# Prefix sums of the mLSTM state as three fp32r products by half chunks, and the S5 half of the output projection made among the steps of the cell

## The chip, the cores and the metric

The kernel runs on all 8 cores of one Trainium2 chip, as one program on each core. The metric is the device time in microseconds (us) of the slowest core. The sequence of 2048 tokens is cut into 8 pieces of 256. Each core computes its own 256 tokens and a halo of 128 before them (three tiles of 128 tokens, `NT = 3`), and goes itself through the tokens ahead of these to get the recurrent states it starts from. No core waits for another.

## The reference, cut to what matters

Two layers: an S5/mLSTM layer and a sliding-window attention layer. The change touches the end of the first. The mLSTM carries a state over chunks of 128 tokens, and the layer ends in one projection of both halves:

```python
# mlstm_cell, one chunk of 128 tokens
w_k = jnp.exp(w_log - m_new[..., None])
decay = jnp.exp(b_last + m_st - m_new)
c_new = decay[..., None, None] * c_st + jnp.einsum('bhs,bhsd,bhse->bhde', w_k, kc, vc)
n_new = decay[..., None] * n_st + jnp.einsum('bhs,bhsd->bhd', w_k, kc)
...
h = rmsnorm(o * h, norm_g) + skip.astype(F32).reshape(M_HEADS, M_HEAD_DIM) * heads(xc)
...
# s5_mlstm_layer
return jnp.concatenate([y_s5, y_m], axis=-1) @ w_out.astype(F32)
# the trunk: x = x + gate * layer(...)
```

`w_out` has 2048 rows and 1024 columns. Its first 1024 rows meet `y_s5`, the other 1024 meet `y_m`.

## The kernel before, in words

The stages follow one another, with a barrier of all engines between them. The four that matter:

- **mix** makes the S5 output `m.ys` and the queries, keys, values and gates of the core's own tokens.
- **prefix_state** gives the state at the start of the own tokens. For 13 chunks `c` of 128 tokens (`PC = 13`) SP loads two 512 KB pieces, `m_d` and `xc_d`, each in rows of 512 bytes, double buffered: the loads of chunk `c + 2` are issued after the third and the fourth `turn` of chunk `c`. TensorE turns each piece in two halves by four transposes (`turn`, L2114, a ring of three PSUM banks `turned`). ScalarE weighs the x half into `xw` (L2042), VectorE copies the m half into `mt` (L2079). `outer` (L2124) adds the product of 128x256 of each head and half to four PSUM banks, in plain fp32, for which TensorE shows two instructions per product; a product with a column of ones (L2129) keeps the row sums. The order on TensorE is `turn`, `outer` of one head, `turn`, `outer`, four times a chunk. VectorE also adds up pieces of 384 KB of `ada_w` (L1724), which GpSimd loads (L1716), two in flight. Behind the chunks the sums are multiplied by the weights of keys and values (L2153, L2165).
- **cell** goes over 3 tiles x 4 heads = 12 units `i`. On TensorE unit `i` is `first(i)` (L2372, L2374, L2381) and then `second(i - 1)` (L2392, L2393, L2397). ScalarE scales keys and the state's product, squares, normalizes and multiplies by the skip weights (`skip`, L2251). VectorE masks (`weigh`, L2285), updates the state (`state`, L2294), makes the output (L2303 to L2311), adds an `ada_w` piece (L1724) and blends the finished tile (`blend`, L2333, L2337) out of the transposed `O`, which has two PSUM banks. The last tile is turned and blended after all units. TensorE has two waits on it: for the state and for the output of the unit before.
- **join** is the output projection. For each of 16 row blocks `k` of `w_out`, TensorE makes 3 tiles x 2 column halves x 3 fp32r products of 128x512 (`split3`, L144 to L146: high x high, high x low, low x high). Ahead of the loop it sums the `ada_w` columns (L2561). ScalarE rounds `y_of(k)` to the high part (L2494) and VectorE makes the low part (L2537), in a ring of 4. VectorE makes the rotary tables at `k == 8` (`angle_tables`, L2508 to L2519). After the last block each of 6 results is multiplied by the gate and added to `x` (L2549, L2551).

**Slabs.** Weights come as slabs of 512 KB, in one order through the whole kernel: SP loads a slab into one of 4 raw buffers (`load`, L1647), ScalarE rounds it (`round`, L1659), VectorE makes the rest (`rest`, L1666), into one of 6 pairs of parts. `load(i)` waits for `rest(i - 4)`. `round(i)` waits for the load and for the use of slab `i - 6`. Each engine takes its instructions in program order, so whatever stands behind a waiting instruction waits too. `OUT_SLAB` is the first slab of `w_out`, `KV_SLAB = OUT_SLAB + 16` the first of the next layer.

## Time and profile before

| what | value |
|---|---|
| median of 3 runs | 1249.47 us (1248.4 to 1328.83) |
| profiled execution, its own time | 1243.86 us |
| span of its slowest core (core 5) | 1242.1 us, mean granted clock 0.917 |
| the other cores | 1221.8 to 1238.7 us |
| median of die 0 and of die 1 | 1229.8 and 1230.1 us |
| TensorE matmul busy, VectorE, ScalarE | 85%, 60%, 37% of the span |
| prefix_state on core 5 | about 764 to 898 us |
| cell | about 901 to 974 us |
| join | about 974 to 1055 us |

A time is from the span's start, on core 5. The granted clock is a share of TensorE's full 2.4 GHz, so 0.50 is 1.2 GHz. A busy TensorE is not one at its peak: its instructions overlap, so the distance between starts says more than the duration. The end of a wait is put down to what was released last.

### The profile page before, as it was taken

Reading aid. Unit: us, or ns where it says so; the run is one execution under the profiler, and the core shown is the slowest. Engines: PE = TensorE matmul, PEld = TensorE weight load, DVE = VectorE, ACT = ScalarE, POOL = GpSimd, SP = SyncE. Lnnn points to the kernel's source line nnn. Section 1 sums busy time; section 2 is a strip of 40 time slices with the busy share of each in tenths; the row PEclk is TensorE's granted clock in tenths of the full one; section 3 lists DMA queues with packets and bytes.
Section 4 is the critical chain, followed back from the end, with each engine's and each line's share of the span. In section 5 each row is a group of like instructions: output and inputs, shape, how many; then the busy total and the mean of one; then the engine's idle time right before and its main releaser. Section 6 shows DMA issues by size and latency. Waiting matters only on the chain. (4 is left out here: it accounts for less than half of the span.)

```text
span 1242.1 us, 16091 instructions; the slowest of 8 cores (1221.8 to 1242.1 us)
## 1 busy us (share of the span) xinstructions
PE 1051.8 (85%) x5637; PEld 830.3 (67%) x5637; DVE 742.4 (60%) x1429; ACT 458.2 (37%) x954; POOL 369.0 (30%) x537
## 2 busy tenths in 40 slices
PE   2579998999998999999984878788886698799677
PEld 1257888888886777777763866556764576696455
DVE  6666565675674777877774883333157454446574
ACT  3467451223221323233323373232234241661462
POOL 0300012245664777777762201111021000000130
PEclk9789998999998999999995989998878699799679
DMA  7950624345446555665535767998082231362002
GB/s 241 336 173 26 134 88 129 106 140 159 135 139 175 158 170 172 176 175 164 155 117 180 246 167 182 236 249 165 3 179 82 92 104 49 110 197 51 1 17 85
DMA packets 184095, 175.81 MB, mean 142 GB/s; under 512 B 58264, under 2 KB 151824, under 8 KB 182864
## 3 DMA queue, kind: packets, MB, share of 16 engines
q1 hardware_dynamic: 142912, 117.62, 35.0%
q10 hardware_dynamic: 36560, 39.74, 9.7%
q0 software_dynamic: 4544, 17.44, 5.6%
q8 instruction: 45, 0.74, 0.3%
q14 instruction: 34, 0.28, 0.1%
HBM read 133.25 MB, written 41.51 MB: 141 GB/s over the span
## 5 line engine op out<-in xcount | busy, mean ns | idle before, releaser
L1002 PE MATMUL pg<-hT,w_hl 128*128 128x512 f32 (+1 forms) x384 | 150.6, 392 | 12.8 <-DVE hT L878 8.3
L1004 PE MATMUL pg<-hT,w_hl 128*128 128x512 f32 (+1 forms) x384 | 145.3, 378 | 0.0
L1003 PE MATMUL pg<-hT,w_hl 128*128 128x512 f32 (+1 forms) x384 | 145.2, 378 | 0.0
L1666 DVE TENSOR_TENSOR slab_parts<-slab_raw,slab_parts 128x1024 fp32r<-128x1024 f32 (+1 forms) x80 | 74.4, 955 | 79.3 <-ACT slab_parts L1659 79.2
L1115 PE MATMUL p_bank<-hT,w_hl 128*128 128x512 f32 x256 | 104.5, 408 | 3.1 <-PEq L609 3.1
L1116 PE MATMUL p_bank<-hT,w_hl 128*128 128x512 f32 x256 | 101.0, 394 | 0.0
L1117 PE MATMUL p_bank<-hT,w_hl 128*128 128x512 f32 x256 | 100.6, 393 | 0.0
L1659 ACT CAST slab_parts<-slab_raw 128x1024 fp32r<-128x1024 f32 (+1 forms) x80 | 64.9, 838 | 80.6 <-PE j_out L146 46.4
L883 DVE TENSOR_TENSOR w_hl<-w_raw,w_hl 128x512 fp32r<-128x512 f32 x50 | 40.9, 841 | 88.6 <-ACT w_hl L677 88.1
L1716 POOL DMA_DIRECT2D ada_and_rows<-in_ada_w x64 | 33.1, 523 | 203.8 <-DVE ada_and_rows L1724 146.0
L1002 PEld LDWEIGHTS pg<-hT,w_hl 128*128 128x128 f32 x384 | 73.8, 192 | 28.4 <-issue 12.6
L1004 PEld LDWEIGHTS pg<-hT,w_hl 128*128 128x128 f32 x384 | 73.8, 192 | 10.7
L1003 PEld LDWEIGHTS pg<-hT,w_hl 128*128 128x128 f32 x384 | 74.0, 193 | 8.9
L1374 DVE SCALAR_TENSOR_TENSOR s_region<-m_blk,cols,s_region 128x512 f32<-128x512 f32 x96 | 71.7, 748 | 2.3
L1115 PEld LDWEIGHTS p_bank<-hT,w_hl 128*128 128x128 f32 x256 | 48.7, 190 | 24.7 <-issue 15.3
L2124 PE MATMUL pf_sum<-pf_m_rows,pf_x_rows 128*128 128x256 f32 x208 | 56.6, 399 | 0.0
L1117 PEld LDWEIGHTS p_bank<-hT,w_hl 128*128 128x128 f32 x256 | 48.7, 190 | 10.6
L2899 POOL TENSOR_TENSOR b_scores<-b_scores,b_stat 128x1024 f32<-128x1024 f32 x8 | 15.1, 1893 | 134.6 <-DVE b_stat L2965 134.6
L1116 PEld LDWEIGHTS p_bank<-hT,w_hl 128*128 128x128 f32 x256 | 48.8, 191 | 9.1
L1343 DVE TENSOR_TENSOR s_region<-p_bank,s_region 128x512 f32<-128x512 f32 x32 | 22.1, 691 | 54.6 <-PE p_bank L1435 44.7
L1240 ACT COPY m_blk<-p_bank 128x512 f32<-128x512 f32 x32 | 18.8, 587 | 88.1 <-PE p_bank L1422 67.9
L2042 ACT ACTIVATE pf_x_rows<-pf_turned,pf_weight 128x256 f32<-128x256 f32 x52 | 21.8, 471 | 73.9 <-PE pf_turned L2114 70.2
(545 smaller groups left out, 2535.8 us busy)
## 6 DMA issues: line engine op xcount, KB each, us to landing
w_raw<-in_ev_w_in SPq DMA_DIRECT2D x50, 256.0 KB, 4.0
ada_and_rows<-in_ada_w POOLq DMA_DIRECT2D x64, 192.0 KB, 7.3
arena<-in_ada_w SPq DMA_DIRECT2D x8, 1024.0 KB, 17.2
u_d<-stage ACTq DMA_DIRECT2D x32, 256.0 KB, 2.8
s5w_d<-gate_sums ACTq DMA_DIRECT2D x32, 256.0 KB, 2.9
s_region<-u_d SPq DMA_DIRECT2D x64, 128.0 KB
s_wt<-s5w_d SPq DMA_DIRECT2D x32, 256.0 KB
m_d<-m_blk ACTq DMA_DIRECT2D x32, 256.0 KB, 4.3
```

The costliest lines, as they stand in the source:

```text
L883: tt(whl[n % 2][:, 1, k], raw[:, k], whl[n % 2][:, 0, k].bitcast(F32), ALU.subtract).then_inc(w_lo, 1)
L1002: nc.tensor.matmul(out, w[:, 0, k, :], x[:, 0, k, :], start=(k == 0), stop=False)
L1003: nc.tensor.matmul(out, w[:, 0, k, :], x[:, 1, k, :], start=False, stop=False)
L1004: last = nc.tensor.matmul(out, w[:, 1, k, :], x[:, 0, k, :], start=False, stop=(k == KC - 1))
L1115: nc.tensor.matmul(out, w(0, k), x(0, k), start=(k == 0), stop=False)
L1116: nc.tensor.matmul(out, w(0, k), x(1, k), start=False, stop=False)
L1117: last = nc.tensor.matmul(out, w(1, k), x(0, k), start=False, stop=(k == n - 1))
L1374: ins = stt(out=acc[s % 2], in0=mb[b][:, j:j + BT], scalar=m.cols[:, w:w + 1], in1=acc[s % 2], op0=ALU.mult, op1=ALU.add)
L1659: last = self.nc.scalar.copy(to(self.part[i % self.PARTS][:, 0]), of(self.raw[i % self.RAW][:]))
L1666: last = self.nc.vector.tensor_tensor(to(p[:, 1]), of(self.raw[i % self.RAW][:]), to(p[:, 0]).bitcast(F32), ALU.subtract)
L1716: pool.dma_start(piece_parts(m, i)[0][h * NS:(h + 1) * NS], rows[i // 2, i % 2, h]).then_inc(m.aw_in[i % 2], 16)
L2124: last = mm(sums[h][:, e * HD:(e + 1) * HD], x, mt[c % 2][:, h * HD:(h + 1) * HD], start=(c == 0 and e == 0), **ends)
```

## The change

**Prefix.** The product of `outer` becomes three fp32r products, high x high, high x low, low x high, as `split3` has them. `xw` and `mt` now hold both parts of one half chunk, one buffer for each half. ScalarE makes the high part of the m half as well as of the x half; VectorE makes both low parts out of the PSUM bank: a subtraction, and two multiply-subtracts of 256 columns. TensorE turns both pieces of half chunk `u` and then takes `outer` of half chunk `u - 1`. The row sums are two fp32r products of 512 columns per half chunk.

**Cell and join.** The 8 row blocks of `w_out` that meet `y_s5` leave the join. Their slabs are cut otherwise: slab `4n + j` holds column half `n` and the row blocks `2j` and `2j + 1`. In the cell `s5_quarter` makes one quarter (6 products of 128x512) of one of 6 results (tile `t`, half `n`) in a PSUM bank `W`, which `O` gives up. There are 24 quarters: one after each `second`, one more after `first(i)` for `i` in 2, 4, 6, 7, 8, 9, 10, and five among the turns at the end. ScalarE makes the high parts of `m.ys` (`high`), VectorE the low ones (`low`, two per unit for the first four units), ScalarE copies a finished `W` out (`evacuate`), and TensorE waits for that before the next result. Slabs `OUT_SLAB + 6` to `+ 11` are rounded in the cell, those up to `+ 9` in units 7 to 10 and the last two at its end. `O` is one bank, so a tile is turned and blended by halves, each half waiting for the one before. The `xc` and `z` pieces of tiles 1 and 2 are loaded into `o_own` and `v_own` of the tile before, when it is done. `skip` of the last tile stands behind `normalize` of the last tile, and slabs up to `+ 11` are loaded.

The join loads slabs `+ 12` to `+ 15` behind `x` and the positions, and runs 8 blocks. In block `k` ScalarE and VectorE make the parts of `ym` and then round slab `OUT_SLAB + 12 + k`. The tables stand at `k == 3`, the copy of the gate row at `k == 2`. `fold` multiplies the S5 result by the gate and adds it to `x`, in blocks 5 to 7.

The diff, cut to its core:

```diff
-    out += [[(whole, rows(a["ev_w_out"][0], k))] for k in range(2 * KC)]
+    out += [[(lambda t: t[:].rearrange("p (k n) -> p k n", k=2),
+              a["ev_w_out"][0].rearrange("(j k p) (h n) -> j h p k n", k=2, p=P, h=2)[j, n])] for n in range(2) for j in range(KC // 2)]
+    out += [[(whole, rows(a["ev_w_out"][0], k))] for k in range(KC, 2 * KC)]
...
@@ prefix_state, scalar
+                        u = 2 * c + half
+                        act.wait_ge(t_done, 2 * u + 1)
+                        if u >= 2:
+                            act.wait_ge(outer_done, u - 1)
+                        nc.scalar.copy(mt[half][:, 0], turned[2 * u % RING][:]).then_inc(m_high, 1)
+                        act.wait_ge(t_done, 2 * u + 2)
...
@@ prefix_state, vector
-                        nc.vector.tensor_copy(mt[c % 2][:, half * 512:(half + 1) * 512], turned[(4 * c + 2 * half) % RING][:]).then_inc(m_copied, 1)
+                        v.wait_ge(m_high, u + 1)
+                        tt(mt[half][:, 1], turned[2 * u % RING][:], mt[half][:, 0].bitcast(F32), ALU.subtract).then_inc(m_low, 1)
+                        v.wait_ge(x_high, u + 1)
+                        for h in range(2):
...
+                            last = nc.vector.scalar_tensor_tensor(out=xw[half][:, 1, cols], in0=turned[(2 * u + 1) % RING][:, cols],
...
@@ prefix_state, tensor
+                    for h in range(2):
+                        for e in range(2):
+                            at = h * HD + e * P
+                            for q, (x, y) in enumerate(((0, 0), (0, 1), (1, 0))):
+                                last = mm(sums[2 * half + h][:, e * HD:(e + 1) * HD], xw[half][:, x, at:at + P], mt[half][:, y, h * HD:(h + 1) * HD],
...
+                for u in range(2 * PC + 1):
+                    if u < 2 * PC:
+                        turn(u // 2, u % 2 * 2)
+                        turn(u // 2, u % 2 * 2 + 1)
+                    if u:
+                        outer(*divmod(u - 1, 2))
...
@@ cell, scalar
+                    for p in range(quarters_by(max(i - 1, 0)) // 4, quarters_by(i) // 4):
+                        evacuate(p)
...
-                    if h == 3:
-                        skip(c)
+                    if h == 3 and c != 1:
+                        skip(c // 2)
+                    if 7 <= i <= 10:
+                        slabs.round(act, OUT_SLAB + i - 1)
                 for h in range(MH - 2, MH):
                     square(LAST, h)
                 root(LAST)
+                for p in range(quarters_by(UNITS - 1) // 4, 2 * NT - 1):
+                    evacuate(p)
                 normalize(LAST)
+                skip(LAST)
+                evacuate(2 * NT - 1)
+                for i in range(10, 12):
+                    slabs.round(act, OUT_SLAB + i)
...
@@ cell, tensor
+                def s5_quarter():
+
+                    p, j = divmod(made[0], 4)
+                    made[0] += 1
+                    n, t = divmod(p, NT)
+                    w = slabs.ready(pe, OUT_SLAB + 4 * n + j)
+                    if p == 0:
+                        pe.wait_ge(y_lo, 2 * j + 2)
+                    elif j == 0:
+                        pe.wait_ge(part_read, p)
...
+                turn(LAST - 1, 0)
+                s5_quarter()
+                s5_quarter()
+                turn(LAST - 1, 1)
+                for _ in range(IN_TAIL - 2):
+                    s5_quarter()
+                for half in range(2):
+                    turn(LAST, half)
...
@@ join, sync
-                slabs.load_to(sp, OUT_SLAB + 12)
+                slabs.load_to(sp, KV_SLAB)
@@ join, scalar
+                for k in range(KC):
+                    if k == 5:
                         act.wait_ge(angles, 1)
...
+                    nc.scalar.copy(part[k % RING][:, 0], m.ym[:, k]).then_inc(y_hi, 1)
+                    slabs.round(act, OUT_SLAB + 12 + k)
@@ join, vector
+                    slabs.rest(v, OUT_SLAB + 12 + k)
+                    if k == 5:
+                        v.wait_ge(gate_in, 16)
+                        v.wait_ge(x_in, 16 * NT)
+                    if k >= 5:
+                        fold(2 * k - 10)
+                        fold(2 * k - 9)
```

## Rows read from the trace of the kernel before

**Rows 1.** Stretches of core 5: busy time of each engine, clock, DMA share, GB/s.
```profile
776.00:856.00 80.00, 65.22 (x324) 44.71 (x324) 30.08 (x36) 23.72 (x53) 13.47 (x26) 0.91 1.10 239
...
901.00:974.00 73.00, 46.55 (x200) 36.80 (x200) 46.54 (x140) 29.54 (x88) 10.34 (x20) 0.76 0.47 110
...
980.00:1056.00 76.00, 70.14 (x289) 55.56 (x288) 35.29 (x56) 21.17 (x32) 0.48 (x3) 0.95 0.31 93
```

**Rows 2.** The same view, a stretch inside the join at full clock.
```profile
986.00:1010.00 24.00, 24.00 (x105) 19.22 (x104) 9.55 (x11) 8.93 (x13) 0.00 (x0) 1.00 0.36 111
```

**Rows 3.** Waits of TensorE's weight loads in the prefix: us in total, times, longest.
```profile
PEld pf_turned L2114 <- DMA pf_m_in<-m_d: 12.5, 6, 3.8
PEld pf_turned L2114 <- DMA pf_x_in<-xc_d: 10.7, 9, 2.4
```

**Rows 4.** Waits of VectorE in the prefix.
```profile
DVE ada_and_rows L1724 <- DMA ada_and_rows<-in_ada_w: 15.5, 6, 5.7
```

**Rows 5.** Timeline of the prefix on TensorE: start us, us, instructions, wait before.
```profile
770.61 0.60 PE L2114 MATMUL pf_turned<-ident,pf_m_in 128*128 128x128 f32 x4
...
771.91 0.60 PE L2114 MATMUL pf_turned<-ident,pf_x_in 128*128 128x128 f32 x4
...
773.30 1.03 PE L2129 MATMUL pf_nsum<-pf_x_rows,ones 128*1 128x512 f32 x4
...
863.38 0.66 PE L2114 MATMUL pf_turned<-ident,pf_x_in 128*128 128x128 f32 x4 [0.58 <-DMA pf_x_in<-xc_d]
...
872.04 1.03 PE L2129 MATMUL pf_nsum<-pf_x_rows,ones 128*1 128x512 f32 x4
```

**Rows 6.** Timeline of a later stage: nine fp32r products of 128x256.
```profile
1075.83 1.23 PE L2820 MATMUL a_bank<-slab_parts,a_hT 128*128 128x256 f32 x9
```

**Rows 7.** Timeline of the cell on TensorE.
```profile
908.12 0.38 PE L2372 MATMUL xp_ks<-ident,q_and_k 128*128 128x128 f32 x2
...
909.65 0.60 PE L2392 MATMUL xp_c<-v_and_o,x_kw 128*128 128x257 f32 x2
...
910.95 0.38 PE L2372 MATMUL xp_ks<-ident,q_and_k 128*128 128x128 f32 x2
...
924.25 1.20 PE L2392 MATMUL xp_c<-v_and_o,x_kw 128*128 128x257 f32 x2 [4.49 <-DVE c_state L2294]
...
957.41 0.91 PE L2397 MATMUL xp_aa<-v_and_o,x_st 128*128 128x257 f32 x2 [2.75 <-DVE x_ha L2303]
...
968.97 1.94 PE L2407 MATMUL xp_o<-ident,x_hs 128*128 128x128 f32 x8 [7.24 <-ACT x_hs L2245]
```

**Rows 8.** Timeline of the cell on VectorE.
```profile
912.32 0.86 DVE L2294 SCALAR_TENSOR_TENSOR c_state<-c_state,decay,xp_c 128x257 f32<-128x257 f32 x2
...
915.68 0.86 DVE L2294 SCALAR_TENSOR_TENSOR c_state<-c_state,decay,xp_c 128x257 f32<-128x257 f32 x2
...
922.10 1.02 DVE L1724 SCALAR_TENSOR_TENSOR ada_and_rows<-ada_and_rows,c_silu 128x768 f32<-128x768 f32 x1 [4.12 <-DMA ada_and_rows<-in_ada_w]
...
972.39 1.22 DVE L2337 TENSOR_TENSOR q_and_k<-q_and_k,x_mz 128x1024 f32<-128x1024 f32 x1
```

**Rows 9.** Timeline of the cell on ScalarE: the skip weights of one tile.
```profile
960.75 2.43 ACT L2251 ACTIVATE x_xc<-x_xc,cols 128x128 f32<-128x128 f32 x8
```

**Rows 10.** DMA issues in the join: KB each, median us from issue to landing.
```profile
ada_and_rows<-in_x SPq DMA_DIRECT2D x3, 512.0 KB, 4.5
```

**Rows 11.** Timeline of the join on ScalarE: one slab rounded.
```profile
990.86 1.05 ACT L1659 CAST slab_parts<-slab_raw 128x1024 fp32r<-128x1024 f32 x1 [2.75 <-PE j_out L146]
```

**Rows 12.** Timeline of the join on VectorE.
```profile
1008.92 1.22 DVE L1666 TENSOR_TENSOR slab_parts<-slab_raw,slab_parts 128x1024 fp32r<-128x1024 f32 x1 [2.52 <-ACT slab_parts L1659]
...
1015.68 0.56 DVE L2537 TENSOR_TENSOR j_part<-q_and_k,j_part 128x384 fp32r<-128x384 f32 x1
...
1046.97 0.69 DVE L2549 TENSOR_TENSOR j_up<-j_out,j_gate 128x512 f32<-128x512 f32 x1 [3.62 <-PE j_out L146]
...
1054.33 0.69 DVE L2551 TENSOR_TENSOR ada_and_rows<-ada_and_rows,j_up 128x512 f32<-128x512 f32 x1
```

More of the change, by code:

```diff
@@ L1999, in prefix_state @@
         xin, min_, rows, wkv = m.xin, m.min, m.pf_rows, m.pf_wkv
-        xw, mt = ([r[:, j] for j in range(2)] for r in rows)
+        xw, mt = ([r[:, j] for r in m.pf_split] for j in range(2))
+        one = sb("pf_one", [P, 2, 2], F32R)
         later = sb("pf_later_decay", [P, MH, PC])
@@ L2067, in L @@
                     v.wait_ge(step.sem, step.add(ins))
+                ts = nc.vector.tensor_scalar
+                for half in range(2):
+                    for r in range(2):
+                        ts(one[:, half, r:r + 1], m.ones[:, 0:1], 1.0 if half == r else 0.0, None, ALU.mult).then_inc(one_ready, 1)
                 L(nc.vector.memset(later[:, :, PC - 1:PC], 1.0))
@@ L2115, in turn @@
                     tr.then_inc(t_done, 1)
-                def outer(c, h):
-                    pe.wait_ge(m_copied, 2 * c + h // 2 + 1)
-                    pe.wait_ge(x_scaled, 2 * c + h // 2 + 1)
-                    ends = dict(stop=(c == PC - 1), skip_group_check=True)
-                    for e in range(2):
-                        x = xw[c % 2][:, h * HD + e * P:h * HD + (e + 1) * P]
-                        last = mm(sums[h][:, e * HD:(e + 1) * HD], x, mt[c % 2][:, h * HD:(h + 1) * HD], start=(c == 0 and e == 0), **ends)
-                        if c == PC - 1 and e:
-                            last.then_inc(sums_done, 1)
-                    if h == MH - 1:
-                        for r in range(2):
-                            rows_sum = mm(nsum[32 * r:32 * r + 1, :], m.ones[:, 0:1], xw[c % 2][:, r * 512:(r + 1) * 512], start=(c == 0), **ends)
-                        rows_sum.then_inc(outer_done, 1)
@@ L2196, in cell @@
         blended, ym_ready = S("blended ym_ready")
+        y_hi, y_lo, quarter, part_read = S("y_hi y_lo s5_quarter s5_part_read")
+        for n in range(2):
+            for j in range(4):
+                slabs.used[OUT_SLAB + 4 * n + j] = (quarter, 4 * (NT * n + LAST) + j + 1)
+        after_first, QUARTERS, IN_TAIL = (2, 4, 6, 7, 8, 9, 10), 4 * 2 * NT, 5
+        assert len(after_first) + UNITS + IN_TAIL == QUARTERS
+        quarters_by = lambda i: i + sum(x <= i for x in after_first)
         step = Tally(m.sem("x_step"))
@@ L2250, in skip, with high, evacuate @@
                     for k in range(KC):
-                        last = nc.scalar.activation(xs[c % 2][:, k, :], xs[c % 2][:, k, :], ACT.Copy, scale=m.cols[:, ROWS["m_skip"] + k:ROWS["m_skip"] + k + 1])
+                        last = nc.scalar.activation(xs[c][:, k, :], xs[c][:, k, :], ACT.Copy, scale=m.cols[:, ROWS["m_skip"] + k:ROWS["m_skip"] + k + 1])
                     last.then_inc(xs_ready, 1)
+                def high(k):
+                    nc.scalar.copy(yh[:, k], m.ys[:, k]).then_inc(y_hi, 1)
+                def evacuate(p):
+                    n, t = divmod(p, NT)
+                    act.wait_ge(quarter, 4 * p + 4)
+                    nc.scalar.copy(m.s5_part[:, t, n * 512:(n + 1) * 512], W[:]).then_inc(part_read, 1)
+                for k in range(2):
+                    high(k)
                 for i in range(UNITS):
@@ L2345, in _ @@
                         output(*divmod(i - 1, MH))
+                    if i < 4:
+                        low(2 * i)
+                        low(2 * i + 1)
                     if i and CELL_PIECE + i <= PIECES:
@@ L2352, in _ @@
                             inverse(c - 1)
-                        if h == 0 and c >= 2:
-                            blend(c - 2)
+                        if h < 2 and c >= 2:
+                            blend(c - 2, h)
+                    if 7 <= i <= 10:
+                        slabs.rest(v, OUT_SLAB + i - 1)
                 variance(LAST)
-                blend(LAST - 1)
+                blend(LAST - 1, 0)
                 inverse(LAST)
-                blend(LAST)
+                blend(LAST - 1, 1)
+                for half in range(2):
+                    blend(LAST, half)
+                for i in range(10, 12):
+                    slabs.rest(v, OUT_SLAB + i)
                 v.wait_ge(ym_ready, NT)
@@ L2493, in _ @@
                         act.wait_ge(used, k - RING + 1)
-                    nc.scalar.copy(part[k % RING][:, 0], y_of(k)).then_inc(y_hi, 1)
-                    i = OUT_SLAB + k + Slabs.PARTS - 2
-                    if OUT_SLAB + Slabs.PARTS <= i < KV_SLAB + 4:
-                        slabs.round(act, i)
+                    nc.scalar.copy(part[k % RING][:, 0], m.ym[:, k]).then_inc(y_hi, 1)
+                    slabs.round(act, OUT_SLAB + 12 + k)
             @block.vector
@@ L2564, in _ @@
                 modulation()
-                for k in range(2 * KC):
+                for k in range(KC):
                     if k == 2:
```

188 lines of the change are left out of this document (110 added, 78 removed).

## The prediction, made before the changed kernel ran

> **What bounds the kernel now.** I read the stretches of the slowest core first, then the waits, then the timelines. No one engine bounds all of it; each of the four stages has its own limit. In the chunks of the prefix the 16 DMA engines are the limit: share 1.10 at 239 GB/s over 80 us, while TensorE is busy 65 of the 80 [rows 1]. Its weight loads wait 12.5 + 10.7 = 23.2 us for the two pieces [rows 3]. In the cell nothing is full: TensorE 46.6 of 73 us, VectorE 46.5, mean clock 0.76 [rows 1]. There a chain of VectorE, ScalarE and TensorE sets the pace: VectorE's steps follow each other in 915.68 - 912.32 = 3.36 us [rows 8], where TensorE needs 910.95 - 908.12 = 2.83 us [rows 7]. In the join TensorE is never idle: 105 instructions in 24.00 us, a product of 128x512 each 0.229 us [rows 2].
>
> **Prefix.** One product of `outer` takes two fp32 instructions now. From one turn to the next it is 771.91 - 770.61 = 1.30 us [rows 5], in which lie the four starts of the turn, 0.11 us each (0.60 us less a tail of 0.27, by three), and the four instructions of one head: (1.30 - 0.44) / 4 = 0.215 us each, 0.43 a product. Three fp32r products of 256 columns: nine take 1.23 us with a tail of some 0.28 [rows 6], so 0.119 each and 0.357 a product. With 8 products a chunk that saves 8 x 0.073 = 0.6 us. The row sums stay as they are: 1.03 us for four instructions before [rows 5], 4 x 0.229 = 0.92 us after [rows 2]. So TensorE's chunk falls from about 4 x 1.30 + 0.95 = 6.2 us to 5.5 us, 13 x 0.7 = 9 us in all. But a chunk lasts 8.6 us: 770.61 is the third turn of chunk 1 and 863.38 the second of chunk 12, so (863.38 - 770.61 + 1.30) / 11 [rows 5]. The bytes make it so, and they don't change [rows 1]. Most of the 9 us turns into waiting. What shows is the end. From the turn of the last x piece to the end of the last row sums there are 872.04 + 1.03 - 863.38 = 9.7 us [rows 5]. After the change there are three `outer` of 12 x 0.119 + 0.46 = 1.9 us, three turns of 0.44 and about 0.3 us of waiting for the last low part: 7.3 us, a gain of 2.4. The start loses about 1: the fourth turn now waits for a copy and then a subtraction, some 0.6 + 0.7 us, where it waited for one copy, and the second x load is issued that much later. I take **-2**. Bounds: -8 if TensorE was the limit in nearly all chunks, +3 if the longer chain of ScalarE and VectorE delays loads.
>
> **Cell.** TensorE gets 24 quarters of 6 x 0.229 = 1.37 us, 33 us [rows 2]. Before, steps with a tile to come take 1.53 + 1.30 = 2.83 us at full clock, `first` and `second` [rows 7]. Step by step after the change, at full clock: step 0 1.5; steps 1, 3, 5 with one quarter 4.2 each; steps 2, 4, 6, 7, 8 with two 5.6 each; steps 9, 10 (short `second`, about 0.43) 4.7 each, step 11 3.3, the last `second` 0.4, two half turns 0.9. Sum: 1.5 + 12.6 + 28 + 9.4 + 3.3 + 0.4 + 0.9 = 56.1 us. To it come:
> +3, an estimate: the stage begins after a barrier's pause, at half clock, as TensorE went on behind the pause at 924 [rows 7].
> +6, two waits. In steps 2 and 3 the last quarter needs `low(5)` and `low(7)`, which VectorE makes behind `state` and `output` of that same step: 0.9 + 1.5 us and two parts of about 0.55 [rows 8, 12], some 3 us each after `second`.
> +3, since in steps 8 to 11 VectorE has 3.36 us a step, one rest of 1.22 us more [rows 12] and the blends, and falls behind TensorE; ScalarE's `root` and `round` add to it.
> +1.4, the quarter behind `second(10)`.
> That is 69.5 us to the end of `second(11)`, against 957.41 + 0.6 - 901.1 = 57 us now [rows 7]: +12.5. VectorE's wait of 4.12 us for an `ada_w` piece, which now costs TensorE 4.49 us [rows 7, 8], is gone in this sum, since the loads of tile 1 come later and a step is longer.
> The tail behind `second(11)` takes 973.6 - 958.0 = 15.6 us now [rows 7, 8]. After the change `skip` of the last tile stands between `normalize` and `blend` with 2.43 us [rows 9], but squares and variance are no earlier, as `skip` of tile 1 stands where it stood. The quarter that begins the sixth result waits for `evacuate(4)`, which ScalarE makes only after `root`, and four quarters (5.5 us) then stand ahead of the turns of the last tile. The blend by halves through one bank adds about 1, the rests of the last two slabs 2.4 [rows 12]. I get 20.5 us, +5. With the clock at half over the four quarters, which follow a pause of some 3 us, up to 5 more; the present tail shows that: 8 transposes took 1.94 us after a pause of 7.24 [rows 7]. I take **+18** for the cell. Bounds: +8 (no wait for low parts, VectorE keeps up) and +24 (half clock in the tail, and one more wait for `ada_w`).
>
> **Join.** Eight blocks of 18 x 0.229 = 4.12 us leave: **-33**. Three new waits appear, all since each engine goes in order. (1) In block 0 ScalarE rounds slab `+ 12` before it makes the part of block 1. That slab is loaded behind the three pieces of `x` and the positions, which are issued only after the column sums. With 1.7 us of issue, 4.5 us of landing [rows 10] and another 512 KB it is there some 8 us after the sums; then come 1.05 of rounding [rows 11], 0.5 for the part, 1.22 for the rest, the modulation and 0.56 for the low part [rows 12]: block 1 starts at 11.7, where block 0 ends at 4.1 to 6.7. Wait: 5 at least. (2) The copy of the gate row at `k == 2` waits for TensorE's transpose at its own block 2, so the part of block 2 is made only then: 1.9. It was two blocks ahead before. (3) The tables, 1015.68 - 1008.92 - 1.1 = 5.7 us on VectorE [rows 12], hid behind a ring filled four deep. Now they stand behind the late block 2, at `k == 3`: TensorE waits about 4. `fold` (12 operations of 0.69 us, by the row of the same shape [rows 12]) keeps up in blocks 5 to 7, and the end behind the last block, 1054.33 + 0.69 - 1046.97 = 8.1 us [rows 12], is unchanged. So -33 + 5 + 1.9 + 4 = -22, and pauses of 4 to 7 us put the clock to half behind them: after a pause of 4.49 us the first product took 1.20 us, twice its 0.60 [rows 7]. About 5 us of such time at half clock behind waits (1) and (3) each, half of it lost and some of it hidden by the next wait: +3. I take **-19**. Bounds: -28 if slab `+ 12` comes in time, -14 if all three waits are longer by a third and the clock stays at half.
>
> The Trainium skill, "TensorE: Matmul & The Clock Gate", section "Back-to-back issue gap", states a sustained spacing of about 131 ns at 512 columns in a stream of weight loads and matmuls. By that the 144 products moved would be 18.9 us, not 33, and both the gain of the join and the price of the cell would shrink. The trace has 229 ns a product [rows 2], and the measurement decides. The same page, section "Why this matters for your kernels", advises against idle gaps between bursts, since the clock drops; that speaks against this join with its new gaps, and by that rule they cost more than their own length, as the sum has it.
>
> **Sum.** -2 + 18 - 19 = -3 us against the profiled execution's 1243.86 (span 1242.1 and 1.8 around it): 1241. The median of the runs is 5.6 us above that execution, so **1246 us** as a median. What the next layer finds, slabs up to `KV_SLAB + 3` rounded, is the same.
>
> **Rivals.**
> (A) The steps hide the quarters. TensorE has 73 - 47 = 26 us idle in the cell and a clock of 0.76 [rows 1]; denser work would hold the clock, and the tail too. Cell +9, join -25, prefix -4: -20, 1229. For it: in the join, where TensorE doesn't pause, the clock is 1.00 [rows 2]. Against: the waits for low parts and the order of `evacuate(4)`. Chance 0.22, half of it beyond 2%.
> (B) The prefix is bound by TensorE after all, TensorE being busy for 65 of 80 us there. All of the 9 us shows: -8 there instead of -2, 1240. Against: rows 1 and 3. Chance 0.10.
> (C) Slower: VectorE becomes the gate of the prefix. It waits 15.5 us for `ada_w` pieces now, up to 5.7 at a time [rows 4], and nothing late stands behind them but a copy. After the change both low parts do, without which no `outer` runs, no turn, no next load. VectorE's work in a chunk is 2 x (0.7 + 0.9) + 16/13 x 1.02 = 4.4 of 8.6 us, so it decides when a piece comes over 4.2 us late. If all those waits fall on the path: +15.5 instead of -2, 1263. Against: pieces and chunks share the same bytes, so the chunk is mostly late too. Chance 0.10.
> (D) The change saves nothing in the join: slabs can't follow, so TensorE waits each block. Against: the join moves 93 GB/s, well under half of what the chunks do [rows 1], and one slab goes into each block as before. +14 in all, 1263. Chance 0.03.
> The forecast has 0.55.
>
> **Range.** 1228 to 1262: from (A) to (C), which takes in the bounds taken together except their far corners. Two per cent of 1249.5 is 25 us, about what can be told from no change. Faster by over 2% (under 1224.5): half of (A) and a little of (B), 0.13. Slower by over 2% (over 1274.5): the far ends of (C) and (D), 0.03. Within 2%: 0.84.
>
> **What would show it.** In the new profile: prefix chunks still about 8.5 us apart with DMA share over 1; `outer` products 0.119 us apart; TensorE's longest waits in the cell at the third and fourth quarter (low parts) and behind `evacuate(4)`; in the join a wait of 5 us or more ahead of block 1, and smaller ones ahead of 2 and 3; cell about 91 us, join about 57 us from the first block. It is wrong if TensorE doesn't wait ahead of block 1, if the cell is under 82 us, or if the chunks come closer than 8 us.

## The result, and the profile after

The changed kernel took 1258.79 us as a median (1257.08 to 1261.83), the kernel before beside it 1249.04: a ratio of 1.0092, interval 1.0059 to 1.0125. Forecast were 1246 us, a little faster. So it is slower, by 7 to 16 us, inside the range given and on the other side of no change.

In the profiled execution the cores of one die ran at a lower clock than the others, so the readings below are from the other die (cores 0 to 3), mostly from core 2. Means in us, each stage cut at the first or last instruction of one kind on TensorE (the join up to VectorE's last addition):

```
                          to the  prefix  cell  column  join   rest
                          prefix                sums
before, 8 cores            760.9   130.8  70.8    5.1   74.8  188.5
after, cores 0 to 3        761.9   127.8  96.7    5.1   56.4  186.9
after minus before          +1.1    -2.9 +25.9    0.0  -18.3   -1.6
forecast                       0      -2   +18      0    -19      0
```

The join's term is there, the cell's is not. The prefix's has the right sign, but the cores differ more than that: 127.2 to 137.0 us before, 124.5 to 131.5 on these four after. Cores 0 to 3 against the same cores before give -2.2, +26.3 and -18.1 for the three stages. All 8 cores of the profiled execution give +27.4 for the cell, and the two runs below that have the same cell give +26.9 and +28.2, so its price is 26 to 28 us. What stands ahead of the prefix is the same code and still varies from 760 to 770 us in the mean between executions, and on single cores from 755 to 779; stages are therefore compared, not spans. Of the 11.5 us that the ratio gives, the stages of cores 0 to 3 explain 4.1.

Stretches of core 2 after, by columns as in [rows 1]: the chunks of the prefix, the cell, four stretches of the cell, each behind a wait of TensorE of 2 us or more (the last two in the tail, which is what follows the last `second`), and the join.

```profile
776.00:856.00 80.00, 62.63 (x442) 54.38 (x442) 48.67 (x79) 35.95 (x77) 13.84 (x27) 0.92 1.05 245
887.00:982.00 95.00, 74.76 (x344) 60.72 (x342) 57.96 (x154) 41.37 (x109) 10.44 (x21) 0.92 0.35 94
...
902.00:907.00 5.00, 5.00 (x20) 4.15 (x18) 0.44 (x2) 1.35 (x4) 1.03 (x2) 0.67 0.27 79
...
939.00:944.00 5.00, 4.47 (x18) 3.79 (x19) 4.00 (x13) 1.51 (x3) 1.03 (x2) 0.66 0.55 160
960.00:964.00 4.00, 4.00 (x14) 3.19 (x13) 1.94 (x9) 3.26 (x10) 0.00 (x0) 0.59 0.00 2
966.00:970.00 4.00, 3.35 (x10) 2.70 (x11) 1.43 (x8) 2.87 (x9) 0.00 (x0) 0.59 0.00 0
987.00:1045.00 58.00, 40.81 (x148) 31.52 (x148) 31.39 (x54) 11.83 (x19) 0.00 (x0) 0.85 0.34 103
```

Neither the cell nor the join is full on TensorE: 20 of 95 us and 17 of 58 us are idle. In four stretches of the cell the granted clock lies between 0.59 and 0.67, between the two levels of 2.4 and 1.2 GHz, which is to say at the lower one for most of the stretch.

**Prefix.** The timeline of core 2 on TensorE, which answers to [rows 5]: a half chunk early on, and the last turn and the last row sums.

```profile
771.24 0.60 PE L2130 MATMUL pf_turned<-ident,pf_m_in 128*128 128x128 f32 x4
...
772.03 1.67 PE L2145 MATMUL pf_sum<-pf_split 128*128 128x256 f32 x12
773.54 0.63 PE L2150 MATMUL pf_nsum<-pf_split,pf_one 128*2 128x512 f32 x2
774.00 0.60 PE L2130 MATMUL pf_turned<-ident,pf_m_in 128*128 128x128 f32 x4
...
857.42 0.63 PE L2130 MATMUL pf_turned<-ident,pf_m_in 128*128 128x128 f32 x4
857.89 0.60 PE L2130 MATMUL pf_turned<-ident,pf_x_in 128*128 128x128 f32 x4
...
861.98 0.62 PE L2150 MATMUL pf_nsum<-pf_split,pf_one 128*2 128x512 f32 x2
```

A half chunk takes TensorE 774.00 - 771.24 = 2.76 us, a chunk 5.52 (forecast 5.5). A product of `outer` takes (773.54 - 772.03) / 12 = 0.126 us, not 0.119. Taken as in the forecast, from the third turn of chunk 1 to that of chunk 12, the chunks are (857.42 - 771.24) / 11 = 7.8 us apart on this core where they were 7.9; on core 5 they went from 8.6 to 8.0. The DMA share is 1.05. The end gains 2.3 us, as forecast: from the last turn to the end of the row sums it is 861.98 + 0.62 - 857.89 = 4.7 us, where it was 872.04 + 1.03 - 866.04 = 7.0, by the last turn before, on core 5:

```profile
866.04 0.60 PE L2114 MATMUL pf_turned<-ident,pf_x_in 128*128 128x128 f32 x4
```

The start loses 1 us, as forecast: the fourth turn begins 4.5 us into the stage on core 2, and began at 3.4.

**Cell.** TensorE's waits on core 2, cell and join together (what waited and for what; total, times, longest):

```profile
PE xp_s_product L2500 <- DVE s_low L2403: 6.8, 2, 3.8
...
PE j_sums L2671 <- POOL j_halves L2574: 5.4, 1, 5.4
PE xp_s_product L2500 <- ACT s_product L2299: 4.9, 3, 2.4
...
PE xp_ks L2447 <- PEq L2016: 3.9, 1, 3.9
...
PE xp_aa L2472 <- DVE x_ha L2364: 2.1, 1, 2.1
...
PE xp_o L2482 <- DVE q_and_k L2394: 1.3, 1, 1.3
```

The wait for `j_halves` is the cell's end, and the 3.9 us stand ahead of the stage in both kernels. The others are new or moved. The wait for `x_ha` was there before as well, with 2.75 us [rows 7]. Where they are, and how TensorE's products are spaced behind them:

```profile
901.16 0.47 PE L2500 MATMUL xp_s_product<-slab_parts,x_y_high 128*128 128x512 f32 x1 [3.76 <-DVE s_low L2403]
...
902.00 0.63 PE L2500 MATMUL xp_s_product<-slab_parts,x_y_high 128*128 128x512 f32 x1
902.43 0.63 PE L2501 MATMUL xp_s_product<-slab_parts,x_y_high 128*128 128x512 f32 x1
...
910.25 0.47 PE L2500 MATMUL xp_s_product<-slab_parts,x_y_high 128*128 128x512 f32 x1 [3.01 <-DVE s_low L2403]
...
939.53 0.77 PE L2500 MATMUL xp_s_product<-slab_parts,x_y_high 128*128 128x512 f32 x1 [2.40 <-ACT s_product L2299]
...
959.01 0.67 PE L2472 MATMUL xp_aa<-v_and_o,x_st 128*128 128x257 f32 x2 [2.06 <-DVE x_ha L2364]
...
966.65 0.71 PE L2500 MATMUL xp_s_product<-slab_parts,x_y_high 128*128 128x512 f32 x1 [2.15 <-ACT s_product L2299]
...
970.83 0.39 PE L2500 MATMUL xp_s_product<-slab_parts,x_y_high 128*128 128x512 f32 x1
971.06 0.39 PE L2501 MATMUL xp_s_product<-slab_parts,x_y_high 128*128 128x512 f32 x1
...
982.31 1.86 PE L2671 MATMUL j_sums<-j_halves,ada_and_rows 128*128 128x2 f32 x8 [5.43 <-POOL j_halves L2574]
```

Starts of 902.43 - 902.00 = 0.43 us apart are the half clock; 971.06 - 970.83 = 0.23 is the full one. The Trainium skill, "TensorE: Matmul & The Clock Gate", section "Back-to-back issue gap", gives a single product of 512 columns N/1.2 ns cold, which is 427, and the trace agrees; its sustained 131 ns at full clock is again not what these rows show.

VectorE, which makes the low parts, and ScalarE, which copies a finished result out of the one accumulator:

```profile
896.64 1.02 DVE L1726 SCALAR_TENSOR_TENSOR ada_and_rows<-ada_and_rows,c_silu 128x768 f32<-128x768 f32 x1 [2.31 <-DMA ada_and_rows<-in_ada_w]
...
900.00 1.02 DVE L2403 TENSOR_TENSOR s_low<-s_out,x_y_high 128x384 fp32r<-128x384 f32 x2
...
979.22 2.35 DVE L1666 TENSOR_TENSOR slab_parts<-slab_raw,slab_parts 128x1024 fp32r<-128x1024 f32 x2
```

```profile
935.15 1.70 ACT L2282 ACTIVATE x_hs<-x_hs,x_small 128x256 f32<-128x256 f32 x4 [4.93 <-DVEq L2384]
936.76 1.03 ACT L1659 CAST slab_parts<-slab_raw 128x1024 fp32r<-128x1024 f32 x1
...
938.82 0.57 ACT L2299 COPY s_product<-xp_s_product 128x512 f32<-128x512 f32 x1
...
969.24 2.43 ACT L2288 ACTIVATE v_and_o<-v_and_o,cols 128x128 f32<-128x128 f32 x8
```

The low parts stand behind the mask, the state and the output of their unit, and all of these behind VectorE's wait of 2.31 us for the `ada_w` piece of the unit before: they end at 901.0, the quarter starts at 901.16. The copy of 938.82 stands behind a normalization, for which ScalarE itself waits 4.93 us for VectorE, and a rounding; TensorE has been idle since 937.1. In the tail the skip product (969.24) and the rests of two slabs (979.22) stand on the way to the column sums.

**Join.** The three forecast waits, on TensorE, and what ScalarE does ahead of the first two:

```profile
1001.68 0.77 PE L144 MATMUL j_out<-slab_parts,j_part 128*128 128x512 f32 x1 [8.36 <-DVE j_part L2644]
1010.38 0.47 PE L144 MATMUL j_out<-slab_parts,j_part 128*128 128x512 f32 x1 [1.44 <-DVE j_part L2644]
1018.09 0.77 PE L144 MATMUL j_out<-slab_parts,j_part 128*128 128x512 f32 x1 [3.26 <-DVE j_part L2644]
```

```profile
998.16 1.04 ACT L1659 CAST slab_parts<-slab_raw 128x1024 fp32r<-128x1024 f32 x1 [15.79 <-DMA slab_raw<-in_ev_w_out]
999.12 0.51 ACT L2596 CAST j_part<-q_and_k 128x384 fp32r<-128x384 f32 x1
...
1008.98 0.26 ACT L2593 COPY j_gate_row<-j_sums 8x128 f32<-8x128 f32 x1 [8.01 <-PE j_sums L2678]
```

ScalarE stands at the rounding of a slab that lands at 998.16, and the part of block 1, for which everything is there, is made behind it. Forecast were 5 or more, 1.9 and 4 us; they are 8.36, 1.44 and 3.26, 13.1 in all.

### The profile page after: what moved, and what is told of

It is laid out like the page before. It is cut to its first block and busy times, and to the rows that moved or that the text cites. A ratio compares the mean times of both kernels' runs of the same rounds, so it can differ in the third digit from the quotient of the medians.

```text
span 1255.3 us, 16379 instructions; the slowest of 8 cores (1221.0 to 1255.3 us)
## 1 busy us (share of the span) xinstructions
PE 1060.2 (84%) x5741; PEld 853.8 (68%) x5741; DVE 770.8 (61%) x1497; ACT 473.5 (38%) x985; POOL 370.1 (29%) x537
## 5 line engine op out<-in xcount | busy, mean ns | idle before, releaser
L1116 PE MATMUL p_bank<-hT,w_hl 128*128 128x512 f32 x256 | 101.2, 395 | 0.0
L1659 ACT CAST slab_parts<-slab_raw 128x1024 fp32r<-128x1024 f32 (+1 forms) x80 | 64.6, 838 | 72.7 <-DMA slab_raw<-in_ev_w_out 18.1
L688 ACT COPY stage<-pg 128x512 f32<-128x512 f32 x32 | 18.8, 587 | 86.1 <-PE pg L1004 86.0
L2145 PE MATMUL pf_sum<-pf_split 128*128 128x256 f32 x312 | 48.0, 308 | 0.3 <-DVE pf_split L2092 0.2
```

Of the source, the lines that this page charges most:

```text
L1116: nc.tensor.matmul(out, w(0, k), x(1, k), start=False, stop=False)
L1659: last = self.nc.scalar.copy(to(self.part[i % self.PARTS][:, 0]), of(self.raw[i % self.RAW][:]))
L2145: last = mm(sums[2 * half + h][:, e * HD:(e + 1) * HD], xw[half][:, x, at:at + P], mt[half][:, y, h * HD:(h + 1) * HD], start=(c == 0 and ...
```

## The experiments

First each half of the change alone, and each part's TensorE work made thin. All ratios are to the kernel before on the same chip.

**The prefix alone** (the change's edits of the prefix in the kernel before, nothing else).

> The kernel before with the change of the prefix only. Theory 1 (the loss is made in the cell, the prefix is bound by its transfers): ratio to the kernel before 0.996 to 1.000, chunks still about 8.5 us apart, the stage some 2 us shorter. Rival (the longer chain of ScalarE and VectorE delays the loads and the loss is made here): ratio 1.005 to 1.012. Rival (TensorE was the limit): ratio 0.993 or less, the stage 8 us shorter.

Measured: 1.003, interval 0.9998 to 1.0062. Prefix 127.2 us (-3.6), cell 70.6, join 75.2. The ratio lies between theory 1 and the first rival and by its interval rules out neither; the third, 0.993, falls. By its stages the cell and the join are as before, so the loss isn't made here. A shorter time isn't shown either.

**The output projection's half alone** (the other edits, with the prefix of before).

> The kernel before with the move of the S5 half only, slab layout included. Theory 1 (the cell pays 26 us, the join gives 18 back): ratio 1.008 to 1.014, cell and column sums together about 101 us on an undisturbed core instead of 75, join about 56 instead of 74. Rival (the loss is in the prefix): ratio 0.995 to 1.002.

Measured: 1.0139, interval 1.01 to 1.0178. Prefix 131.0, cell 97.7 (+26.9), join 56.6 (-18.2). As theory 1 has it. By stages the loss is all here, and the two halves add up to the changed kernel: prefix 127.2 and 127.8, cell 97.7 and 98.2, join 56.6 and 56.9 us, the last two over all 8 cores. Their ratios don't add up as well: 1.003 and 1.0139 would give 1.017, and the changed kernel has 1.0092. That difference is open.

**Thin quarters:** the changed kernel with one product in six of each quarter; its results lack the rest.

```
-    mm(W[:], high, x(0), start=(k == 0), stop=False)
-    mm(W[:], high, x(1), start=False, stop=False)
-    last = mm(W[:], low, x(0), start=False, stop=(k == KC - 1))
+    if k % 2 == 0:
+        last = mm(W[:], high, x(0), start=(k == 0), stop=(k == KC - 2))
```

> The changed kernel with 1 instead of 6 products in each of the 24 quarters: five sixths of the S5 half of the projection are left out, every wait, copy and low part stays. It takes 24 x 5 x 0.229 = 27 us of TensorE work out of the cell. Theory 1a (the cell is bound by TensorE's own time): the cell gets 20 to 27 us shorter, ratio to the changed kernel about 0.98. Rival 1b (waits on VectorE and ScalarE set the cell, TensorE's work lies in their shadow): 5 to 10 us shorter, ratio about 0.995.

Measured: 0.9984 (0.9953 to 1.0015), cell 84.7 us. Of 24 x 5 x 0.229 = 27.5 us of TensorE work taken out, 13.5 show, which lies between the two theories. With a sixth of the work left in the quarters, 24 x 0.229 = 5.5 us, the cell is still 13.9 us longer than before: at least 8.4 of them are order, waits and the clock behind them, not TensorE's work.

**Thin outer products:** the prefix alone, with one of three part products (the prefix sums lack their low parts).

```
- for q, (x, y) in enumerate(((0, 0), (0, 1), (1, 0))):
+ for q, (x, y) in enumerate(((0, 0),)):
```

> As e1, with one instead of three products in the prefix sums (the two with a low part are left out; the low parts are still made). It takes 13 x 8 x 2 x 0.119 = 25 us of TensorE work out of the chunks. Theory 1 (transfers set the pace): the stage gets 1 to 4 us shorter than in e1, all of it behind the last load. Rival (TensorE sets it): 15 to 25 us shorter, ratio 0.98.

Measured: 0.997 (0.9934 to 1.0006), prefix 122.6, 4.6 us less than with all three. It takes out 208 of 312 products of 0.12 us, 25 us; a fifth shows, a little more than theory 1 had. About 1 us of it lies behind the last turn (4.7 to 3.8 us), the rest at the start and among the chunks, which are 7.6 us apart where they were 7.8. Its row of core 2, columns as in [rows 1]:

```profile
776.00:856.00 80.00, 56.51 (x300) 43.35 (x300) 49.16 (x81) 38.12 (x82) 13.51 (x26) 0.78 1.08 258
```

TensorE is busy for less of the time, the clock is down to 0.78, and the DMA share stays at 1.08. TensorE's weight loads wait 15.4 + 7.7 us for the two pieces there. The transfers set the pace of the chunks.

Then the order, one region at a time, on the changed kernel.

**The join's order.** High parts of blocks 0 to 3 first, then the gate row's copy, the tables and the slabs' rounding.

```
@@ join, scalar, in the loop over k (before the two edits: copy of the gate row at k == 2, round at each k)
-  slabs.round(act, OUT_SLAB + 12 + k)
+  if k == RING - 1:
+      act.wait_ge(gate_turned, 1); copy of the gate row
+      slabs.round(act, OUT_SLAB + 12); slabs.round(act, OUT_SLAB + 13)
+  if k >= RING:
+      slabs.round(act, OUT_SLAB + 10 + k)
   behind the loop: slabs.round(act, OUT_SLAB + 18); slabs.round(act, OUT_SLAB + 19)
@@ join, vector: rests in the same places, angle_tables() at k == RING - 1
@@ join, tensor: the gate row is transposed at k == 1, not 2
```

> The changed kernel with another order in the join alone: ScalarE and VectorE make the parts of blocks 0 to 3 first, and only then the gate row's copy, the tables and the slab's roundings. Two theories of the join of 57 us. (W) The three waits that the changed join's order makes, ahead of blocks 1, 2 and 3 (13.1 us on core 2, longest 8.4), hold it: they go, the half clock behind them goes too, and the join falls by 10 to 14 us, to 43 to 47 us; the kernel comes to 0.997 to 1.000 of the kernel before. (D) Something else ends last there (the slabs' landing, or the halves' parts one block at a time): the join stays within 3 us of 57 and the ratio stays at 1.009.

Measured: 0.9928 (0.9881 to 0.9975); join 41.1 us, cell 99.0. On core 2 TensorE has no wait of over 0.1 us in the join; on cores 1 and 5 one of 0.83 and 1.37 us is left. (W) holds, by more than it said: the join loses 56.9 - 41.1 = 15.8 us (means of 8 cores; 15.4 on cores 0 to 3), the 13.1 of the waits on core 2 and 2 to 3 us, which is what half clock behind them leaves. 41.1 is 144 products of 0.229 = 33.0, a little half clock at the start, and the end on VectorE.

**Low parts early.** Parts made four in a unit, in units 0 and 1.

```
@@ cell, vector
-  if i < 4:
-      low(2 * i); low(2 * i + 1)
+  if i < 2:
+      for k in range(4 * i, 4 * i + 4): low(k)
@@ cell, scalar: high(k) likewise
```

> The changed kernel with the halves' low and high parts of x made four in a unit, in units 0 and 1, and not two in each of units 0 to 3. (W) TensorE's two waits for low parts (3.76 and 3.01 us on core 2, with half clock behind the first) go, and VectorE is done with them sooner: the cell falls by 5 to 8 us from 98, the ratio to the kernel before is 1.002 to 1.005. (C) VectorE's and ScalarE's own steps of units 0 and 1 stand in a chain, and four parts ahead of them delay the units by what is saved later: the cell changes by less than 3 us, ratio 1.009.

Measured: 0.9984 (0.9948 to 1.0019), cell 88.5, 9.7 less, more than either theory had (against the same cell in the two runs above, 97.7 and 99.0, it is 9.2 and 10.5). TensorE's waits left in the cell of core 2, but for the column sums' at its end:

```profile
PE xp_s_product L2500 <- ACT s_product L2299: 4.9, 3, 2.4
PE xp_ks L2447 <- PEq L2016: 3.9, 1, 3.9
PE xp_aa L2472 <- DVE x_ha L2364: 2.0, 1, 2.0
PE xp_o L2482 <- DVE q_and_k L2394: 1.3, 1, 1.3
```

Two waits are gone, of 6.8 us in all on core 2, where the cell lost 6.9, and of 6.0 on core 0, where it lost 9.9: there the half clock fell from 8.4 to 6.7 us by the reading below, and 1.2 us of other waits went too.

**The cell's order.** The same, and the skip product of each tile ahead of the normalization of the tile before (so none is left in the tail), roundings ahead of root and normalization, the last unit's normalization ahead of the last evacuations, six quarters in the tail with the two turns among them.

```
-  after_first, QUARTERS, IN_TAIL = (2, 4, 6, 7, 8, 9, 10), 4 * 2 * NT, 5
+  after_first, QUARTERS, IN_TAIL = (2, 4, 6, 8, 9, 10), 4 * 2 * NT, 6
@@ cell, scalar, behind the evacuations of the unit
+  if h == 3:
+      skip(c)
+  if 7 <= i <= 10:
+      slabs.round(act, OUT_SLAB + i - 1)
   if h == 2 and c:
       root(c - 1)
... (slab roundings and `skip` no longer behind these)
@@ cell, tensor, tail: turn, two quarters, turn, quarters (were: three quarters, then both turns)
```

> The changed kernel with another order in the cell: the parts early (as in the run before this), a tile's skip product taken ahead of its normalization and so the last one out of the tail, ScalarE's roundings ahead of root and normalization, the last unit's normalization ahead of the last evacuations, six of the quarters in the tail with the two turns between them. (O) What the cell cost over its TensorE work was order: the thin quarters showed 84.7 us with nearly no work in them, 14 over the kernel before. Then the cell falls by 12 to 16 us, to 82 to 86, and the ratio is 0.996 to 1.000. (T) TensorE's own time for the quarters (27 us) sets it: the cell stays above 92 us, with the new order's gain at 6 us or less, ratio 1.004 or more.

Measured: 0.9889 (0.9813 to 0.9964), cell 78.8: below what (O) gave. It is order that makes most of the cell's new length, and (T) falls.

**The skip product alone** of this, on the kernel with the parts early.

```
+  if h == 3:
+      skip(c)
-  if h == 3 and c != 1:
-      skip(c // 2)
...
-  skip(LAST)
```

> The kernel with the parts early, and one thing more: each tile's skip product is made at its own fourth unit, ahead of the tile before's normalization, so that none is left in the tail. It is one piece of the order that took the cell from 88.5 to 78.8 us. (S) The skip product of 2.43 us stands on the tail's chain between normalization and blend, and nothing else of the order matters as much: the cell falls by 2.5 to 4 us, to 85 to 86. (R) It was hidden behind the evacuation and the turns of the last tile, which wait for four quarters anyway: the cell stays above 87.5, and the whole 9.7 us belong to the roundings' place and the tail's order.

Measured: 0.9966 (0.9947 to 0.9985), cell 84.9, 3.6 less; the tail from the end of `second(11)` to the column sums goes from 22.4 to 19.4. (S) holds for the size. Its other half, that nothing else matters as much, doesn't: the rest of the cell's order is worth another 6.1 us. It shows ahead of the tail (65.5 to 59.2 us up to the end of `second(11)`, the tail 19.4 to 19.6), where 1.4 of the 6.3 us are the quarter that went into the tail; there it costs nothing that shows.

**Both orders,** and the rounding and the rests of slabs `+ 10` and `+ 11` in blocks 1 and 2 of the join.

> Both orders, and the two slab roundings of the cell's tail in the join's blocks 1 and 2. If the two regions are independent the gains add: 10 to 14 us of the join and, by (O), 12 to 16 us of the cell, so 22 to 30 us under the changed kernel, 0.985 to 0.993 of the kernel before, faster than both. If (T) holds for the cell: 0.995 to 1.000. If the roundings put into blocks 1 and 2 make waits ahead of the blocks behind them, the join is 3 to 5 us longer than in the first of these runs.

Measured: 0.966 (0.9571 to 0.9749), 1208.22 us. Cell 74.8, column sums 3.8, join 41.3. That is below all three forecasts: by stages 40 us of the mean core under the changed kernel, where 22 to 30 were expected. It took another 4 us of the cell's tail (15.9 us, before 16.2) and nothing from the join. Run again:

> The kernel with both orders and the new prefix a second time, since its first interval was wide (0.957 to 0.975) and the one with the old prefix came to 0.972. (I) The new prefix is worth the 1 to 3 us that its first stage tables showed: 0.969 to 0.971, cell 74 to 76 us, join 40.5 to 42. (N) It is worth nothing that can be measured once TensorE has time left there: 0.971 to 0.974, and the prefix stage lies within 1 us of the 127.3 us of the run with the old one.

Measured: 0.9803 (0.9747 to 0.986), 1218.24 us. The stages are the same (cell 75.5, join 41.3, prefix 127.5); the two intervals just meet, so what is faster here is told as 2 to 3.4%. What stands ahead of the prefix, 760.1 us in one and 765.2 in the other, is 5 us of the 10 between them.

The cell of the first of the two on core 2, columns as in [rows 1], up to the end of `second(11)` and whole, and TensorE's waits in it:

```profile
891.00:949.00 58.00, 56.48 (x285) 48.08 (x286) 45.03 (x118) 32.30 (x86) 10.37 (x20) 0.97 0.58 158
891.00:966.00 75.00, 69.49 (x347) 57.85 (x347) 55.63 (x153) 40.19 (x108) 10.90 (x26) 0.98 0.45 122
```

```profile
PE xp_ks L2441 <- PEq L2016: 3.9, 1, 3.9
PE xp_s_product L2494 <- ACT s_product L2299: 2.3, 1, 2.3
PE xp_aa L2466 <- DVE x_ha L2360: 1.5, 1, 1.5
PE xp_o L2476 <- ACT x_hs L2282: 0.4, 1, 0.4
```

TensorE is busy 69.5 of 75 us at a clock of 0.98, where it was 46.6 of 73 at 0.76 [rows 1].

**Both orders, thin quarters.**

> The kernel with both orders, its quarters cut to one product in six as before (what is left out: five of the six products of each quarter, so the first eight results of the output projection are wrong). TensorE's work in the cell falls by some 27 us. (P) With both orders TensorE is what bounds the cell: it waits for 4 of its 75 us there, at full clock. Then the cell falls below the 70.8 us of the kernel before, to 62 to 68, down to the chain of VectorE and ScalarE. (V) VectorE's and ScalarE's steps set the 75 us just as much: the cell stays at 71 to 75.

Measured: 0.971 (0.9674 to 0.9746), cell 68.4, join 40.9. The cell is below both that of before and what (V) gave, and 0.4 us above (P)'s range: TensorE bounds it, but taking 27.5 us of its work out is worth only 6.4. TensorE waits for VectorE and ScalarE as soon as the quarters are thin, and by the reading below it loses 7.5 us to the lower clock, where it lost 1.9:

```profile
PE xp_aa L2466 <- DVE x_ha L2360: 6.0, 2, 3.1
PE xp_o L2476 <- DVE q_and_k L2390: 4.2, 3, 2.1
...
PE xp_s_product L2495 <- ACT s_product L2299: 2.8, 2, 1.9
```

**Both orders, prefix of before.**

> The kernel with both orders and the prefix of the kernel before (fp32 outer products by whole chunks). It gives the prefix's own worth in the better kernel. (I) The prefix stands by itself: it is 130 to 131 us in place of 127 to 128, everything else is the same, and the time is 0.2 to 0.4% above that of the kernel with both orders, 0.967 to 0.970 of the kernel before. (F) The finer chunks of the prefix also decide in what state the cell starts (loads, pieces): the cell's or the join's time changes by over 2 us.

Measured: 0.9719 (0.9704 to 0.9734), between the two runs with the new prefix. Its prefix took 127.3 us, not the 130 to 131 of (I), and the cell 74.9 and the join 40.7, so (F) falls too. In the repeated run (N) holds for the stage, 127.5 us against 127.3, while its ratio of 0.9803 lies outside both forecasts: here the new prefix is worth nothing that these runs can tell.

The means of the prefix over all runs: new 127.1 to 129.9 us (ten executions with all its products), old 130.8, 131.0 and 127.3.

## Why the prediction was wrong

**The failed step is the cell: "I take +18".** It is +26 to +28, beyond the upper bound of 24. The join was forecast -19 and is -18. The prefix was forecast -2; the pair of profiles gives -3, and over all runs old and new can't be told apart. With the right cell the forecast's sum would have been -2 + 26 to 28 - 19, +5 to +7, slower.

Part by part, by the forecast's own terms (means over the cores, up to the end of `second(11)`, then the tail):

- *Steps at full clock and the start, 56.1 + 3 = 59.1 us.* Nearly right. With most waits gone, that stretch measures 59.2 us (cell's order) and 58.9 us (both orders), but with one quarter fewer in it, 1.4 us, so 57.7 is what to hold against them.
- *"+6, two waits" for the low parts.* The waits were forecast at their two places and are 3.76 and 3.01 us on core 2, 3.01 both on core 0. But taking them away gave 9.7 us in the mean. The forecast left the clock out of this term, and it dropped VectorE's wait for an `ada_w` piece, which stands ahead of the first of them on core 2 still (2.31 us).
- *"+3" for steps 8 to 11 and "+1.4".* The 1.4 for the quarter behind `second(10)` is counted twice: step 11 has it in its 3.3. Measured, another 6.3 us go with ScalarE's and TensorE's order, 1.4 of them the quarter that moved, and 0.6 with the skip product: 5.5 against 3. The forecast had VectorE fall behind there and said of ScalarE only that it "adds to it". The wait it did not name is TensorE's for ScalarE: one accumulator, and its copy behind a normalization, which itself waits for VectorE, and a rounding, 2.40 us at 939.53, with the half clock up to 943.
- *The tail, 20.5 us.* It is 22.2 to 22.4. "Up to 5 more" for half clock was named and not taken; the stretches 960:964 and 966:970 have 0.59.
- *The base.* +12.5 and +5 were taken against core 5, whose cell of 73.5 us holds a stall of 4.49 us [rows 7] that the mean core (70.8) has less of. As a length, the forecast was 69.5 + 20.5 = 90 us and the cell is 98; as a difference the base adds 2 more. It was the slowest core of one execution, not a typical one.

Most of the 8 us missing in the length is one thing, the clock. Cut a core's cell into stretches of 1 us, take TensorE's busy time of each times one less the granted clock, and add: so much of its work was lost to the lower clock. In the run with the join's order, whose cell is the changed kernel's:

```
core                         0     1      2     3     4      5     6      7
cell, us                   97.9  100.5  101.2  94.4  100.5  98.6  100.4  98.5
lost to the lower clock     8.4   11.1   11.9   3.4   11.0   9.2   11.0   9.2
difference                 89.5   89.4   89.3  91.0   89.5  89.4   89.4  89.3
```

Seven of eight cores have the same difference, 89.3 to 89.5. The cores run the same instructions and meet the same waits, and what sets them apart by up to 7 us is the clock behind the waits. The mean is 9.4 us (in the changed kernel's own profile 7.5 on cores 0 to 3, 10.0 on all). The forecast had 3, for the start alone, and 87 for the rest: so 5 to 6 of the 8 us are clock and 2 to 3 waits and steps. Before, 8.5 us are lost by the same sum, but behind waits of a chain, and with both orders 1.9, which is the start. The forecast let this loss fall from 8.5 to 3 us; in the changed kernel it is still 7.5 to 10. So the mechanism was the one forecast, and the waits that it named are where it put them; what was mis-sized is above all the clock behind them, and one wait, behind the evacuation at 938.82, was missing. The share of the clock comes out of this sum and out of the cores side by side: no run here holds the clock and leaves the waits.

The Trainium skill, "TensorE: Matmul & The Clock Gate", section "Why this matters for your kernels", advises against gaps between bursts, as the clock drops. Here waits of 13.1 us cost the join 15.8. The prediction reckoned with that in the join and in its figure came out right; in the cell, whose new waits are of the same kind, it priced the two waits for low parts at their own length.

**The rivals.** (A), the steps hide the quarters, had -20 and was wrong for this kernel; its mechanism is right, though, as soon as the order is: 33 us of work then cost the cell 4 to 5 us (74.8 and 75.5 against 70.8), at a clock of 0.97. (B) falls, by the thin outer products. (C) falls: VectorE waits 10.0 us for `ada_w` pieces after on core 2, and the prefix is no longer than before. (D) falls: -18, and -33.5 with the join reordered. Its own sum, -2 + 18, would have been +16 and not +14.

**The marks.** Outer products 0.119 apart: 0.126. DMA share over 1: 1.05. A wait of 5 or more ahead of block 1: 8.36. Longest of the cell's new waits at the third and fourth quarter: yes, on core 2; behind `evacuate(4)`: 2.15 at 966.65, and a longer one, not forecast, behind the evacuation at 938.82. Join about 57: 56.4. Cell about 91: 97 to 98. Chunks 8.5 apart: 7.8 on core 2 and 8.0 on core 5. The mark "closer than 8" was set from core 5 alone, and core 2 was at 7.9 before, so that mark couldn't tell the cases apart.

**What stays open.** The changed kernel's ratio gives 7 to 16 us, and the stages of the mean core about 4 to 6. The time is that of the slowest core, and what stands ahead of the prefix, the same code, differs by as much from core to core and from one execution to the next (756 to 774 us over the cores after). With one profiled execution a kernel it can't be told whether the change has any part in the rest. What a pause does to the clock is open too, as the last section shows.

## What to carry to other kernels

Work moved beside a chain costs little only if it brings no wait for an engine that has something else queued first: here 33 us of TensorE work cost the cell 26 to 28 us in one order and 4 to 5 in another. For each new wait, list what stands ahead of the releasing instruction on its own engine, put operands that everything needs first and slab roundings and rests last, and price a pause of TensorE at its length and, where the clock falls behind it, half of the stretch at the lower clock (in the join here 13.1 us of waits cost 15.8). Take the base of a difference from the mean core, not from the slowest.

## What was not expected of the hardware

The same pause in the same place of the same code was followed by either clock. Ahead of the fourth quarter core 0 and core 2 both waited 3.01 us in one execution. Behind it core 0 had a clock of 0.66, core 2 of 1.00; on core 2, pauses of 2.06 to 2.40 us elsewhere in the cell were followed by 3.4 us at the lower clock. First core 0, whose wait ends at 921.60, then core 2, whose wait ends at 910.25 (columns as in [rows 1]):

```profile
922.00:927.00 5.00, 5.00 (x20) 4.13 (x19) 0.38 (x1) 3.34 (x11) 1.03 (x2) 0.66 0.27 79
```

```profile
911.00:916.00 5.00, 5.00 (x27) 4.27 (x26) 0.62 (x3) 4.05 (x13) 1.03 (x2) 1.00 0.27 79
```

The length of a pause alone doesn't tell what follows it. Cells of 94.4 us on one core and 101.2 on another, in one execution of the same code, come of it.
